# Output product of a two-block network: three parts of K instead of two, with one branch's rounds spaced further

**Profile.** How to read it: one execution, slowest core, us unless ns; L and a number is a source line. 1 busy time by engine, 2 the same in 40 slices (tenths; PEclk the granted TensorE clock), 3 DMA queues, 4 the chain that set the end, 5 groups by cost and what they waited for, 6 DMA issues and landing times.

```text
span 3063.8 us, 52304 instructions
## 1 busy us (share of the span) xinstructions
PE 2978.6 (97%) x21930; PEld 2636.7 (86%) x21930; DVE 2095.3 (68%) x2869; ACT 1415.0 (46%) x1977; POOL 238.2 (8%) x201
## 2 busy tenths in 40 slices
PE   8999999998999999999999999999989999999998
PEld 7899988887888888888888899889877888888887
DVE  6486873744755688888878985465677666666666
ACT  5343542533544573544535554444335444454453
POOL 1100321110100100000000310010010000000002
PEclk9999999999999999999999999999999999999999
DMA  7555566666744668988888877755345565666554
GB/s 249 167 166 154 158 207 206 222 194 194 236 146 152 213 190 274 282 272 274 281 272 277 276 233 231 226 150 169 117 131 158 183 188 178 201 186 184 181 186 131
DMA packets 527580, 619.94 MB, mean 202 GB/s; under 512 B 19450, under 2 KB 443541, under 8 KB 525984
## 3 DMA queue, kind: packets, MB, share of 16 engines
q1 hardware_dynamic: 518672, 586.31, 61.9%
q0 software_dynamic: 3344, 23.78, 2.2%
q10 hardware_dynamic: 5328, 6.49, 0.6%
HBM read 608.12 MB, written 8.39 MB: 201 GB/s over the span
## 4 chain that ended last, share of the span: by engine, by line
PE 90%; DVE 6%; ACT 2%; issue 1%; DMA 0%; POOL 0%; ACTq 0%; POOLq 0%; DVEq 0%; SPq 0%
PE psum L605 37%; PE psum L606 19%; PE psum L574 6%; PE psum L576 6%; PE psum L577 6%; PE psum L639 2%; DVE wlo L531 2%; PE psum L641 2%; PE psum L642 2%; PE psum L1830 1%; PE psum L706 1%; DVE cacc L1118 1%; PE psum L2061 0%; PE psum L2283 0%; PE psum L2542 0%
## 5 line engine op out<-in xcount | busy, mean ns | idle before, releaser
L524 ACT ACTIVATE whi<-wraw 128x1024 fp32r<-128x1024 f32 (+1 forms) x948 | 978.3, 1034 | 993.4 <-PE psum L606 691.9
L531 DVE TENSOR_TENSOR wlo<-wraw,whi 128x1024 fp32r<-128x1024 f32 (+1 forms) x948 | 1152.5, 1231 | 247.0 <-ACT whi L524 246.5
L605 PE MATMUL psum<-g,whi 128*128 128x512 f32 x2816 | 996.9, 396 | 10.5 <-DVE g L2582 4.1
L605 PE MATMUL psum<-h,whi 128*128 128x512 f32 x2240 | 791.0, 395 | 3.6 <-DVE wlo L531 2.7
L606 PE MATMUL psum<-g,wlo 128*128 128x256 f32 x2816 | 787.6, 280 | 0.0
L605 PEld LDWEIGHTS psum<-g,whi 128*128 128x128 f32 x2816 | 529.6, 188 | 139.1 <-issue 8.4
L606 PE MATMUL psum<-h,wlo 128*128 128x256 f32 x2240 | 634.1, 283 | 0.0
L606 PEld LDWEIGHTS psum<-g,wlo 128*128 128x128 f32 x2816 | 529.7, 188 | 0.5
L605 PEld LDWEIGHTS psum<-h,whi 128*128 128x128 f32 x2240 | 421.4, 188 | 101.5 <-DVE wlo L531 3.3
L606 PEld LDWEIGHTS psum<-h,wlo 128*128 128x128 f32 x2240 | 422.0, 188 | 0.1
L574 PE MATMUL psum<-h,whi 128*128 128x256 f32 x1040 | 304.2, 293 | 24.0 <-DVE h L958 13.5
(11 more groups left out here) (484 smaller groups left out, 3218.6 us busy)
## 6 DMA issues: line engine op xcount, KB each, us to landing
wraw<-in_ffn_w SPq DMA_DIRECT2D x256, 512.0 KB, 4.9
wraw<-in_w_in SPq DMA_DIRECT2D x204, 512.0 KB, 3.7
wraw<-in_ada_w SPq DMA_DIRECT2D x192, 512.0 KB, 4.2
wraw<-in_ffn_w_up SPq DMA_DIRECT2D x160, 512.0 KB, 3.6
wraw<-in_w_out SPq DMA_DIRECT2D x64, 512.0 KB, 3.6
wraw<-in_ffn_w_down SPq DMA_DIRECT2D x64, 512.0 KB, 4.5
wraw<-in_xattn_wk SPq DMA_DIRECT2D x32, 512.0 KB, 4.5
wraw<-in_xattn_wv SPq DMA_DIRECT2D x32, 512.0 KB, 5.4
```

Source lines behind the costliest of these rows:

```text
L524: e.activation(high(i), raw(i), ACT.Copy).then_inc(*hi.up(i))
L531: e.tensor_tensor(low(i), raw(i), high(i).bitcast(F32), SUB).then_inc(*lo.up(i))
L605: e.matmul(both_of(g, j), w_hi[:, kk, s:s + 128], X[:, k, :], start=k == 0, stop=False, skip_group_check=True)
```

**Starting point.**

| | us |
|---|---|
| median of 3 runs | 3065.69 (3064.89 to 3066.82) |
| profiled execution | 3065.57 |
| its span | 3063.8 |
| TensorE busy in the span | 2978.6 |
| VectorE busy | 2095.3 |
| ScalarE busy | 1415.0 |
| mean granted TensorE clock | 0.992 of full |

**Task.**

```python
o1, o2 = NA_WIDTH, NA_WIDTH + FN_WIDTH            # 1024, 1536
def merge_groups(a, f, hy, g):
    return jnp.concatenate([rmsnorm(a, g[:o1]), rmsnorm(f, g[o1:o2]), rmsnorm(hy, g[o2:])], axis=-1)
...
y = merge_groups(a, fourier_mix(f),
                 hyena_mix(hy, hy_conv_w[l], hy_conv_b[l], hyena_kernel_spectrum(L, *filt), hy_bias[l]),
                 mix_norm_g[l])
x = x + g1 * (y @ w_out[l])
```

**Patch.** The output product gets three parts of K: `outa` as before, `outb` with k-tiles 8 to 11 (Fourier) and `outc` with 12 to 15 (hyena). Both new parts are narrow (`gemm_p`), so a block of theirs is one chunk, and each part adds its tiles to the residual by one scaled addition. All of `outb` (eight chunks) now runs beside the side work, and `outc` follows when the side work is over. The wait of TensorE for the Fourier group's rows ahead of `outb` falls away, as narrow blocks use no bank of the Fourier branch. In each hyena round two empty steps are added between forward transform and inverse, on all engines, and the debt per chunk is 2.0 instead of 2.2, so there are exactly two steps a chunk. ScalarE squares two tiles at a time, as each chunk of `outc` finishes two.

```diff
-RHY = 2.2
+RHY = 2.0
@@ plans
         made(plan("outa", "w_out_2", 0, 8, cols(0, 2048, 256), "v"))
-        made(plan("outb", "w_out_2", 8, 8, cols(0, 2048, 256), "v", 2))
+        made(plan("outb", "w_out_2", 8, 4, cols(0, 2048, 256), "v"))
+        made(plan("outc", "w_out_2", 12, 4, cols(0, 2048, 256), "v"))
@@ new eviction, first_part_v with the signal for the squares
+        def last_part_v(e, g, q, t, what):
+            e.wait_ge(*mm.at("tile", g, q))
+            e.scalar_tensor_tensor(XT[:, t, :], tile_of(g, q), MOD[:, 32 + t, 0:1], XT[:, t, :], MUL,
+                                   ADD).then_inc(*ev_v.up((what, g), ("x", "out2", t)))
@@ hyena_v, behind L2480
-                yield
+                yield from idle(3)
@@ hyena_a, behind the copies
-                for _ in range(7):
-                    yield
+                yield from idle(9)
@@ second_v
-            product_done(e, "outb")
+            product_done(e, "outc")
@@ tensor
-            e.wait_ge(*fou.a.at("y", 3))
-            e.wait_ge(*mgd.a.at("rt", 8))
-            product = gemm_wide_p(e, PL["outb"], GX[:, 8:16, :], lambda e, k: e.wait_ge(*mgd.v.at("lo", 8 + 4 * (k // 4))))
-            side.beside(part(product, 2), RHY)
+            side.beside(gemm_p(e, PL["outb"], [(GH[:, 8:12, :], GL[:, 8:12, :])], lambda e, k: e.wait_ge(*mgd.v.at("lo", 8))), RHY)
             side.rest()
-            made(product)
+            made(gemm_p(e, PL["outc"], [(GH[:, 12:16, :], GL[:, 12:16, :])], lambda e, k: e.wait_ge(*mgd.v.at("lo", 12))))
@@ vector
-            product = stream(e, lo_to, 2, PL["outb"],
-                             lambda e, g, q, t, what: add_v(e, "out2", g, q, t, what, lambda t: MOD[:, 32 + t, 0:1]))
-            side.beside(part(product, 2), RHY)
+            side.beside(stream(e, lo_to, 2, PL["outb"], first_part_v), RHY)
             side.rest()
...
-            made(product)
+            made(stream(e, lo_to, 2, PL["outc"], last_part_v))
@@ scalar
-            product = stream(e, hi_to, 3, PL["outb"], None, lambda e, t: squares_a(e, "out2", t, ACA[:, :], SQA, "acc"))
-            side.beside(part(product, 2), RHY)
+            side.beside(stream(e, hi_to, 3, PL["outb"]), RHY)
             side.rest()
...
-            made(product)
-            for t in range(13, 16):
+
+            def block_squares(e, block):
+                for t in (2 * block, 2 * block + 1):
+                    squares_a(e, "out2", t, ACA[:, :], SQA, "acc")
+
+            made(stream(e, hi_to, 3, PL["outc"], None, block_squares))
+            for t in range(14, 16):
```

**Estimate beforehand.** TensorE, working 97% of the span, was taken as the bound. Waits +2.3, refill +0.3, clock +0.45 and columns +1.2 gave +4.2 us on 3065.57, so 3069.8 us, range 3064.0 to 3074.0.

**After the run.** Run time stayed within half a per cent, up by 0.16%.

| | before | after |
|---|---|---|
| median of 18 runs each, us | 3064.88 (3060.13 to 3068.93) | 3069.76 (3066.10 to 3072.55) |
| ratio, 95% interval | | 1.0016 (1.0010 to 1.0022) |
| profiled execution, us | 3065.57 | 3066.82 |
| its span | 3063.8 | 3065.0 |
| stage of the product: first Fourier matmul to first FFN matmul | 2154.82 to 2301.32: 146.50 | 2152.23 to 2303.08: 150.85 |

The kernel became 0.16% slower, within what was called no change. The two profiled executions are only 1.25 us apart, though their stages differ by 4.35. The work ahead of the stage, which both share, took 2.59 us less in the second one and that behind it 0.56 less. The medians differ by 4.88. So the stage is read from the traces here, and the whole from the medians.

A forecast was written before the change was run, and what follows sets the result against it.

The forecast's parts named there:

- The rule of the queue: VectorE at each chunk: splits a weight, does that chunk's side steps, and only then evicts the finished output tiles.
- The table of steps: Stage of the product: which TensorE and VectorE side steps follow each chunk, at 2.0 steps a chunk instead of 2.2.
- Sizes of the waits: TensorE in the product's stage: four new waits of 1.1, 0.8, 2.9 and 4.4 us, 9.2 against 6.9 before.
- The old 3.23: TensorE's 3.23 us wait before the second round's inverse transforms, ended by VectorE; forecast to go.
- The held sum: VectorE's imaginary sum, held while GpSimd runs beside it: 2.43 us; chunk 18 waits 2.9 us, or 1.7 if not held.
- Columns and refill: TensorE: 128 k-tiles as three narrow matmuls add 1.2 us; refill after two more waits adds 0.3 us.
- The end of the product: Last evictions and squares of the output product: no change, bounds -0.3 and +0.7 us.
- The clock behind 4.42: TensorE at 1.2 GHz after chunk 23's wait, forecast at 4.4 us: costs 1.9 us, against 1.45 before.
- chunk 18's wait: TensorE waits 2.9 us for chunk 16's PSUM pair, evicted behind side steps; no slow clock after it.
- clock pays twice: Slower rival: chunk 18's wait also drops TensorE to 1.2 GHz, +7.0 us in all, 3072.6 us; chance 0.24.
- cover works: Faster rival: no chunk waits for a PSUM pair, waits 0 to 1.9 us, 3058.4 to 3060.5 us; chance 0.09.
- Only half of it: Same-time rival: imaginary sum not held, chunk 23's wait as long as before, 3067.3 us; chance 0.17.

The follow-up runs named there:

- the kernel that evicts first: Changed kernel, but VectorE evicts finished outa and outb tiles before that chunk's side steps: median 3061.52 us, ratio 0.9997, stage 145.25 us.
- the covered version: Changed kernel with evictions ahead of side steps and one more empty step between hyena's two rounds: median 3057.16 us, ratio 0.9974.
- GpSimd behind the sum: Changed kernel, but GpSimd's real part of the spectrum product waits for VectorE's imaginary sum: median 3066.85 us, ratio 1.0006.
- three matmuls for two: Kernel before, only outb's pairs of 512 and 256 columns replaced by three matmuls of 256: median 3066.80 us, ratio 1.0002.
- sum sooner: Changed kernel, evictions first, extra empty step between hyena's rounds, imaginary sum in the fourth spectrum product's step: median 3056.88 us, ratio 0.9976.
- spacing only: Kernel before with two more empty steps per hyena round and 2.0 steps a chunk, product still in two parts: 3072.91 us, ratio 1.0031.
- split only: Changed kernel with the old spacing and 2.2 steps a chunk, so only the three-part split: median 3066.15 us, ratio 1.0008.

**Why the prediction was right, point by point.**

The forecast was 3069.8 us, the median is 3069.76. That they agree to 0.1 us is luck: the interval of the ratio alone is 3.7 us wide, the median of the kernel before was 0.8 lower over 18 executions than over the three of the forecast, and the stage of the same program came out at +4.35 us in one trace and +7.13 in the other, against the +4.2 of the sum. What can be judged is the steps.

- *The rule of the queue* (evictions behind side steps, read from the late L1983 of the earlier trace rows) is shown by the kernel that evicts first: the same instructions in another order, 5.6 us less.
- *The table of steps* held: every wait of the changed kernel was where it put it, and the same stepping gave those of the other schedules within half a microsecond, but for the 1.13 us of the covered version, of which its expectation said nothing.
- *Sizes of the waits*: 1.1, 0.8, 2.9, 4.4 forecast, 1.04, 0.69, 2.87, 4.42 measured. The old 3.23 went as forecast and took the form of 2.87.
- *The held sum*: taken from a split that stood in the same place, 2.43 us from start to start; measured 2.31, and 1.23 without GpSimd beside it. The Trainium skill's rule of one exclusive pair of ports ("SBUF — State Buffer", section "SBUF: two separate sides") agrees with both traces: the held operation ends 1.08 us after GpSimd's in each.
- *Columns and refill*: columns +1.2 forecast, 1.2 measured alone. That leaves about 0.5 of the stage's remainder of 1.69 for the refill, forecast at 0.3; no run isolates it.
- *The end of the product*: nothing forecast; from the last product matmul's end to the FFN 6.33 us before (2294.99 to 2301.32) and after (2296.75 to 2303.08). TensorE's wait for GpSimd's last addition grew from 0.41 to 0.68 inside that.
- *The clock behind 4.42*: 1.9 forecast, 2.0 in both traces of the changed kernel. Behind the same wait it was 2.4 with GpSimd behind the sum (nine slow k-tiles).
- *Wrong: "It decides from a wait somewhere between 3.23 us, which passed warm, and 3.68, which did not"*, and with it that chunk 18's wait gets no slow clock. In the second execution it got four slow k-tiles, and elsewhere 1.2 GHz followed waits down to 1.74 us. The windows of the earlier trace rows that passed at clock 1.00 were so in that execution only: the waits of 1.7 and 2 us in the one from 2147 to 2155 were followed by slow k-tiles in other traces. The rival "clock pays twice", given 0.24, is therefore not another outcome of the kernel but a part of its executions: of two traces one shows it, 1.1 us instead of the 2.35 I had priced. That this trace's stage, +7.13, meets the rival's +7.0 is luck again: 1.4 us of it are slow k-tiles at the stage's start, which the rival did not have.
- *The rival "cover works"* fell: its condition was that no chunk waits for a PSUM pair. What it describes is the covered version, 3057 us, where it had 3058.4 to 3060.5.
- *"Only half of it"* fell with the 2.38 us of the sum and the 4.42 us at chunk 23.

**What to carry to other kernels.**

When side work runs beside a product, ask of each buffer not only when its data is ready but what stands ahead of its release in the releasing engine's queue. Smaller blocks want their buffers back sooner, so a split that makes room for cover can lose it in the same place; evicting ahead of the side steps was worth 5.6 us of the stage here, and an empty step between the rounds with the sum one step sooner another 5.7, 1.1 of them because no k-tile behind a wait in outb ran slow any more. And a wait that is removed by spacing should be followed to the engine that produced it: VectorE was as late as before, only for another reader.

**What the runs showed of the hardware.**

- TensorE's clock after a wait is not fixed by the wait's length. 1.2 GHz followed 1.74 to 1.77 us (three matmuls for two, covered, sum sooner), 2.68 us (twice), 2.87 us (once of two) and 2.93 us (spacing only), and did not follow 3.23 (before) or 3.22 (split only, three matmuls for two). The same program's stage was 150.85 and 153.63 us mostly for this reason. The slow stretches behind waits in the product lasted four to nine k-tiles, 1.1 to 2.4 us.
- In the traces shown here, an operation of VectorE with two SBUF inputs, started while GpSimd's 2.4 us ran, took 2.38 to 2.84 instead of 1.23, and in each case ended 1.08 or 1.09 us after GpSimd's, while one with a PSUM input kept its 1.22 and the eviction its 0.86. In all of them GpSimd had begun first.
- Three weight loads instead of two for the same columns cost 0.009 us a k-tile, in the cadence of the earlier trace rows and again in three matmuls for two (0.3599 against 0.3506).
